# Six gated feed-forward stages on one core: the first two gates side by side in every stage, and where the first down unit is split

## The edit

`first_pair_scalar` and `first_pair_vector` serve all six FFNs, and the gate-by-gate loops start at g2 everywhere. In f2 to f6 this means: ScalarE makes the four copies of g0 and g1 in a row, then the table load, two Silus and two high parts `hh`, and the high part of U + 4 (g3), which stood between g0's and g1's steps, comes after all of these, directly ahead of that of U + 5. VectorE makes the four sums in a row, then the low part of U + 3 (d0), then both products and both `hl`. For f1 the two new arguments work out to the old numbers.

```diff
+def first_down(t):
+
+    return ORDER[t].index(("d", 0))
+
+
 def first_pair_scalar(k, act, t, U):
 
+    hi_to(k, act, U + 3)
     for n in range(2):
         lead_scalar(k, act, t, U + n, n, k.cross[n])
-    hi_to(k, act, U + 4)
+    if t == "f1":
+        hi_to(k, act, U + 4)
     for f in range(2):
         act.wait_ge(*k.s_tt.after(t, f, 0))
         act.e.activation(k.SL[:, f, :], k.cross[f][:, 0, :], ACT.Silu).then_inc(*k.s_sl.inc(t, f))
...
     for n in range(2):
         lead_vector(k, dve, t, n, k.cross[n], k.cross[n])
-    lo_to(k, dve, U + 4)
+    lo_to(k, dve, U + first_down(t))
     for f in range(2):
         dve.wait_ge(*k.s_tt.after(t, f, 1))
         dve.wait_ge(*k.s_sl.after(t, f))
...
 def ffn_scalar(k, act, t, U, filler=None):
-    if t == "f1":
-        first_pair_scalar(k, act, t, U)
+    first_pair_scalar(k, act, t, U)
     for n, (kind, f) in enumerate(ORDER[t]):
-        if t == "f1" and n < 2:
+        if n < 2:
             continue
...
 def ffn_vector(k, dve, t, U, filler=None):
-    if t == "f1":
-        lo_to(k, dve, U + 3)
-        first_pair_vector(k, dve, t, U)
+    lo_to(k, dve, U + first_down(t) - 1)
+    first_pair_vector(k, dve, t, U)
     for n, (kind, f) in enumerate(ORDER[t]):
-        if t == "f1" and n < 2:
+        if n < 2:
             continue
```

## What the kernel has to compute

```python
def swiglu(h, w_gate, w_up, w_down):            # h 256x1024, gate and up 1024x2816, down 2816x1024
    return (jax.nn.silu(h @ w_gate) * (h @ w_up)) @ w_down
```

## The kernel as it stood

| | |
|---|---|
| median of three runs | 1570.86 us (1570.03 to 1573.85) |
| the profiled execution | 1573.46 us, its span 1572.2 us |
| TensorE matmul busy | 1544.7 us, 98% of the span |
| VectorE busy | 1056.6 us, 67% |
| ScalarE busy | 874.6 us, 56% |
| DMA | 285.65 MB, mean 182 GB/s |
| granted TensorE clock | 0.996 of full speed |

### Its profile

One profiled execution on the slowest core, in us unless ns is written; L12 is line 12 of the kernel. 1 busy time (PEld: TensorE's weight loads), 2 busy tenths in 40 slices (PEclk: granted clock), 3 DMA queues, 4 the chain that ended last, 5 costly groups with the idle time before them and its releaser, 6 DMA issues. The chain is left out here.

```text
span 1572.2 us, 26027 instructions
## 1 busy us (share of the span) xinstructions
PE 1544.7 (98%) x10902; PEld 1345.6 (86%) x10902; DVE 1056.6 (67%) x1530; ACT 874.6 (56%) x1295; POOL 138.6 (9%) x139
## 2 busy tenths in 40 slices
PE   9999999999999999999998999999999999999998
PEld 7888898688888988889978888889888889898886
DVE  6676776766666665667976776557756676776566
ACT  6554555655555555556755365555655565665553
POOL 0011020000000010002673001000200010001000
PEclk9999999999999999999999999999999999999999
DMA  8878555346555565555300365563655552455651
GB/s 308 261 238 291 186 201 202 108 174 225 179 189 189 172 216 197 187 188 187 133 12 30 135 246 183 187 210 135 246 200 178 191 185 81 169 207 188 208 171 76
DMA packets 43892, 285.65 MB, mean 182 GB/s; under 512 B 5226, under 2 KB 6250, under 8 KB 12160
## 3 DMA queue, kind: packets, MB, share of 16 engines
q1 hardware_dynamic: 40544, 272.81, 50.0%
q0 software_dynamic: 3232, 11.18, 2.8%
HBM read 278.21 MB, written 5.24 MB: 180 GB/s over the span
## 5 line engine op out<-in xcount | busy, mean ns | idle before, releaser
L255 PE MATMUL P<-xt,whi 128*128 128x512 f32 (+1 forms) x3216 | 718.0, 348 | 5.8 <-ACT whi L229 1.7
L255 PEld LDWEIGHTS P<-xt,whi 128*128 128x128 f32 x3216 | 550.7, 190 | 77.6 <-issue 6.3
L243 DVE TENSOR_TENSOR wlo<-raw,whi 128x2048 fp32r<-128x2048 f32 x243 | 554.7, 2288 | 57.2 <-PE P L255 46.9
L229 ACT ACTIVATE whi<-raw 128x2048 fp32r<-128x2048 f32 x243 | 463.8, 1909 | 138.0 <-PE P L255 86.8
L255 PE MATMUL P<-xt,wlo 128*128 128x256 f32 x2544 | 434.8, 282 | 0.0
L255 PEld LDWEIGHTS P<-xt,wlo 128*128 128x128 f32 x2544 | 383.9, 191 | 18.1
L649 DVE SCALAR_TENSOR_TENSOR AR<-P,AR 128x256 f32<-128x256 f32 x228 | 96.4, 423 | 228.5 <-ACT AR L642 228.4
L255 PE MATMUL P<-whi,hh 128*128 128x512 f32 x504 | 197.4, 392 | 0.9 <-issue 0.8
L255 PE MATMUL P<-wlo,hh 128*128 128x512 f32 x504 | 196.8, 390 | 0.0
L255 PE MATMUL P<-whi,hl 128*128 128x512 f32 x504 | 196.1, 389 | 0.0
L642 ACT ACTIVATE AR<-P 128x256 f32<-128x256 f32 x228 | 85.6, 376 | 117.9 <-PE P L255 117.9
(11 more groups left out here) (259 smaller groups left out, 1039.8 us busy)
## 6 DMA issues: line engine op xcount, KB each, us to landing
raw<-ws SPq DMA_DIRECT2D x247, 1024.0 KB, 4.9
gb<-gains SPq DMA_DIRECT2D x13, 512.0 KB, 7.2
by_distance<-AR POOLq DMA_DIRECT2D x16, 256.0 KB, 4.8
AR<-by_distance POOLq DMA_DIRECT2D x4, 512.0 KB, 5.5
AR<-by_distance POOLq DMA_DIRECT2D x2, 768.0 KB, 8.8
raw<-ws SPq DMA_DIRECT2D x4, 256.0 KB, 5.5
raw<-ws SPq DMA_DIRECT2D x2, 512.0 KB, 6.7
x<-x_in SPq DMA_DIRECT2D x2, 512.0 KB, 10.1
```

Of the source, the lines that this page charges most:

```text
L229: act.e.activation(k.whi[n % NHI][:, :], k.raw[raw_slot(u)][:, :], ACT.Copy).then_inc(*k.s_hi.inc(u))
L243: dve.e.tensor_tensor(k.wlo[n % NLO][:, :], k.raw[raw_slot(u)][:, :], k.whi[n % NHI][:, :].bitcast(F32), ALU.subtract).then_inc(*k.s_lo.in ...
L255: return pe.e.matmul(o, l, r, start=start, stop=stop, skip_group_check=True)
```

## Forecast, written ahead of the run

TensorE was taken to bound the FFNs, so d0's delays move their end: four times 1.21 us plus 0.14 in f4 is 4.98, on 1570.86 giving 1575.8 us. Range for all 1572.2 to 1579.0, the forecast's own 1574.3 to 1577.5.

## Measured

Change in run time: +0.32%.

The changed kernel takes 1575.49 us (median of 15 runs, 1573.40 to 1578.38); beside it the kernel before took 1570.24 (15 runs, 1568.05 to 1573.90). The ratio is 1.0032, with a 95% interval of 1.0025 to 1.0038: 5.25 us slower, 3.9 to 6.0 by the interval. The profiled execution took 1578.38 us, its span 1577.1, 4.9 more than the span before. One later execution, the profiled one of e5_high_later, ran at a granted clock of 0.85 and took 1682.88 us; it does not enter that run's ratio.

The account below looks back on a forecast made before the run.

Parts of the forecast that it names:

- g1's copies: On ScalarE in f2 to f6, start one pass of 3.84 us after g0's, at T0 + 7.93, without waiting for a load.
- T0: TensorE's first matmul of the second pass in an FFN, from which the prediction counts times.
- The chain: VectorE's sums, low part, products and `hl` ahead of d0: d0 at T0 + 12.69, 1.12 us late in f2, f3, f5, f6.
- The restart: On TensorE, d0 starting from a wait runs longer from first to last matmul: 5.34 against 5.25, 0.09 us added.
- The sum: Delays at d0: four times 1.21 us in f2, f3, f5, f6, and 0.14 in f4; 4.98 us slower.
- The idle time: On TensorE, a sign: forecast wrong if its sum rises by 4 to 5 us and the span does not.
- The covers: d0's low part hides ScalarE's table load and Silu, 0.9 us to spare; g3's low part is ready 0.9 us early.
- A: At d0, no wait for `hl`; only f4's gain is left, -1.0 us, 1569.9; chance 0.05.
- C: At g3, its low part comes late and TensorE stops behind d0; 5.7 us more, 1581.5; chance 0.06.
- D: On ScalarE, the table load holds twice its row, 2.56 us; five starts cost 2.0 more, 1577.8; chance 0.07.
- B: In the RWKV stage between f3 and f4, waits absorb f2's and f3's delays; 2.6 us left, 1573.4; chance 0.10.

Follow-up runs that it names:

- e5_high_later: Kernel before, with only the high part of U + 4 moved on ScalarE behind g1's copies in f2 to f6; 1569.55 us against 1571.00, ratio 0.9991.
- e2: Changed kernel with each Silu directly behind its gate's copies on ScalarE in f2 to f6; 1575.69 us against 1569.98, ratio 1.0038.
- e3_both: Changed kernel with d0's low part between the sums and each Silu behind its gate's copies; 1567.98 us against 1569.98, ratio 0.9991.
- e4: Changed kernel with d0's low part moved behind both products and both `hl` in f2 to f6; 1589.03 us against 1569.98, ratio 1.0120.
- e7: Changed kernel with g3's high part ahead of the table load and Silus in f2 to f6; 1584.01 us against 1571.00, ratio 1.0087.
- e9_both_again: Repeat of the changed kernel with low part between the sums and each Silu behind its gate's copies; 1568.91 us against 1571.00, ratio 0.9986.
- e1: Changed kernel with d0's low part moved between g0's and g1's sums on VectorE in f2 to f6; 1570.94 us against 1569.98, ratio 1.0003.

## Review

### Why the prediction was right

The forecast was 1575.8 us and 4.98 us slower; measured were 1575.49 and 5.25. Step by step:

- **g1's copies** were put at T0 + 7.93; in f2 after they start at 345.92, T0 + 7.95, in f4 at 914.31, also T0 + 7.95, with no load ahead. The wait of the earlier trace rows is gone, as said.
- **The chain**: low part at 9.01, product at 11.22, `hl` at 12.12, d0 at 12.69 were worked out; 9.03, 11.23, 12.13 and 12.71 came (347.00, 349.20, 350.10, 350.68 less 337.97). f1 of the kernel before was the right model, because it already ran these steps in this order.
- **The restart** of d0 was to cost 0.09: d0 runs 5.32 from first to last matmul in f2 and 5.33 in f4, against 5.25, so 0.07 to 0.08.
- **The sum**, checked from T0 to T0: f4 to f6 takes 1390.99 - 906.36 = 484.63 us, before 483.27, 1.36 more where 1.35 were forecast for f4 and f5. From f6's T0 to the end of the span it is 186.11 against 184.93, 1.18 for a forecast of 1.21. From f2 to f4 it is 568.39 against 566.41, 1.98 for a forecast of 2.42. That is the one stretch where the sum of the profile falls short, by 0.44, and the 0.38 by which f2 itself starts later, before anything has changed, make up for it. That these two nearly cancel is luck. The 0.38 arise ahead of f2, and the shortfall between T0 of f3 and of f4, where the RWKV stage lies: 367.81 us after, 367.03 before. That the bodies of f2, f3 and f5 are full too, which the earlier trace rows does not show, holds: in f2 before, TensorE is busy for all of the 165 us from 355 to 520, at a granted clock of 1.00.
- **The idle time** of TensorE, the span less its busy time, goes from 27.5 us to 30.3. From f2's T0 on it rises by 4.0, as the five waits of 0.96 without f4's old one of 0.83 make it; ahead of f2, in code that did not change, it is 1.2 lower.
- **The covers held.** The table load ended at 347.87 and the first Silu at about 348.3, ahead of the product at 349.20, and e2 shows that moving them gives nothing. g3's low part ended at 354.63, with 1.6 us to spare before g3 (356.22 in the same timeline) and not 0.9: the bound was a worst case.

Of the rivals, A (d0 does not wait for `hl`) and C (g3 waits) are refuted by the rows above: d0 starts from a wait for `hl` in all five stages, and g3's first matmul follows d0 without one. D, the table load that holds ScalarE longer than its row, is refuted twice: Silu starts 0.02 us after the load in f2 after, and e2. The Trainium skill's figure of 2.66 us for a switch of set ("ScalarE: Activation LUTs", section "What ACT_TABLE_LOAD costs") is not what this trace shows; the load and what stands around it take 1.30 us (346.59 to 347.89). B, that the first delays vanish in the waits of the RWKV stage, would have left 2.6 us, and the interval of the measured difference starts at 3.9. Nor are the 0.44 us above absorbed in waits. From T0 of f3 to T0 of f4, before and after (columns as in the earlier trace rows):

```profile
536.97:904.00 367.03, 355.60 (x3900) 315.81 (x3901) 259.15 (x380) 206.61 (x323) 82.91 (x75) 0.99 0.43 145
```

```profile
538.55:906.36 367.81, 355.36 (x3901) 315.59 (x3901) 260.27 (x380) 206.28 (x323) 82.95 (x75) 0.99 0.42 145
```

TensorE's idle time here, the length less the busy time, rises by 1.02 us, from 11.43 to 12.45, which is f3's new wait; what is shorter, by 0.24, is the time of the matmuls. That time differs between executions anyway: the same stretch has 352.36 us of it in e3_both. Why it was shorter here is not shown.

What the prediction did not weigh is the clock after longer waits. Its waits of 0.96 us left the clock at 1.00; e4's of 2.62 did not in four of five stages, while e7's of 2.96 did in f4 and one of 1.98 in f2 did not. So how long the wait was does not alone decide it. For a delay longer by 1.7 us the same sum was 6 us short, as e4's expectation shows. The prediction also took 4.7 us for the smallest difference that can be told from none; the measured interval, 3.9 to 6.0, is about 1 us to either side.

### What to carry to other kernels

When an engine that runs strictly in order gets a long step between two halves of a chain, count the chain again from the last input that arrives late: the step is free while the engine idles ahead of that input, and delays all that follows once it stands behind it. Here 2.3 us of low part in the idle time between the sums cost nothing by themselves, and behind the sums TensorE lost 1.1 us in each stage that had no wait before. A long instruction that may wait for a load belongs behind the short ones that TensorE waits for; moving only that instruction was the useful part. If another stage already runs the new order, its rows can give the new chain's steps closely, here to within 0.02 us.

### What the runs showed of the hardware

Executions of one kernel differ by several us, and not through the FFNs. e3_both and e9_both_again are the same kernel, with spans of 1565.3 and 1568.8 us. Up to f2's T0 they take 334.68 and 337.15 us, and from f3's T0 to f4's, with the RWKV stage, 364.17 and 365.09; the other stretches from T0 to T0 agree to 0.1 us. TensorE's clock in the mixers has a part in it; how large a part is not shown. The stretch of 296 to 303 us, ahead of f2 (columns as in the earlier trace rows) in the kernel before, the changed kernel and e3_both, one row each:

```profile
296.00:303.00 7.00, 6.79 (x40) 4.36 (x37) 4.34 (x20) 4.99 (x20) 0.00 (x0) 0.76 0.32 132
```

```profile
296.00:303.00 7.00, 7.00 (x32) 4.39 (x32) 3.85 (x17) 3.93 (x16) 0.00 (x0) 0.54 0.18 74
```

```profile
296.00:303.00 7.00, 7.00 (x52) 4.64 (x50) 5.67 (x24) 5.82 (x17) 0.00 (x0) 1.00 0.14 57
```

The granted clock there was 0.76, 0.54 and 1.00 in code that is the same in all three, and 0.76 in e9_both_again. It may fall there or not; e3's profiled span is 6.9 us below the one before, and only about 1.1 of that come from d0. Spans of single profiled executions are therefore no measure of a change of this size here; distances from T0 inside one stage are: those of d0's start repeated to 0.03 us between runs with the same chain.

The view of the chain of waits named the engine that signalled last, and showed an in-order engine's own earlier work as "issue". Half a microsecond of "issue" ahead of the product, with VectorE busy in its timeline, meant that the product waited for its own queue, as e1 and e2 confirm.
